# Weights of a hybrid streaming encoder laid out in DRAM block by block

**Profile.** One profiled execution on the slowest core, in us unless ns is written; L12 is line 12 of the kernel. 1 busy time (PEld: TensorE's weight loads), 2 busy tenths in 40 slices (PEclk: granted clock), 3 DMA queues, 4 the chain that ended last, 5 costly groups with the idle time before them and its releaser, 6 DMA issues.

```text
span 1230.6 us, 20615 instructions; the slowest of 8 cores (1226.2 to 1230.6 us)
## 1 busy us (share of the span) xinstructions
PE 1055.1 (86%) x6640; PEld 535.8 (44%) x6748; DVE 590.8 (48%) x922; ACT 680.5 (55%) x1519; POOL 100.6 (8%) x152
## 2 busy tenths in 40 slices
PE   3947855666998688999999789998998899999997
PEld 1424633232445434444446344443455444444443
DVE  2352477624455655252439657065547752362214
ACT  3442567445656746644438775454459862457334
POOL 1011000010010000001010001101000000000000
PEclk9967967887998789999999899998999999999999
DMA  9969774196799735557799989999975235348451
GB/s 175 206 79 151 130 163 95 44 169 156 154 177 201 188 104 84 155 90 108 225 207 233 223 201 195 213 259 221 331 242 179 79 112 182 127 140 284 156 172 68
DMA packets 94359, 205.44 MB, mean 167 GB/s; under 512 B 10450, under 2 KB 68736, under 8 KB 83088
## 3 DMA queue, kind: packets, MB, share of 16 engines
q0 software_dynamic: 72032, 148.04, 55.5%
q1 hardware_dynamic: 22224, 56.09, 15.6%
HBM read 211.20 MB, written 49.54 MB: 212 GB/s over the span
## 4 chain that ended last, share of the span: by engine, by line
PE 61%; ACT 11%; DMA 10%; issue 8%; DVE 8%; SPq 1%; ACTq 0%; DVEq 0%; another core or an unknown queue 0%; POOLq 0%
PE p_PB L867 16%; PE p_PB L1117 12%; PE p_PA L867 11%; PE p_PA L873 11%; DMA s_ring<-wup 4%; PE p_PA L1117 2%; PE p_PA L1024 2%; PE p_PA L987 2%; PE p_PT L930 2%; DMA copies<-s_ring 2%; ACT s_P L1272 2%; SPq L1858 1%; DMA s_U<-s_mixT 1%; ACT s_tCB L1405 1%; PE p_PB L873 1%
## 5 line engine op out<-in xcount | busy, mean ns | idle before, releaser
L867 PE MATMUL p_PB<-s_hnB,s_ring 128*128 128x512 bf16 (+1 forms) x1058 | 241.5, 379 | 8.5 <-DMA s_ring<-wup 4.2
L1117 PE MATMUL p_PB<-s_ring,s_hid 128*128 128x512 bf16 x873 | 203.5, 383 | 6.5 <-ACT s_hid L1407 3.4
L867 PEld LDWEIGHTS p_PB<-s_hnB,s_ring 128*128 128x128 bf16 x1088 | 106.4, 99 | 124.8 <-issue 14.8
L867 PE MATMUL p_PA<-s_UV,s_ring 128*128 128x512 bf16 x624 | 144.6, 389 | 3.2 <-DVE s_UV L1492 2.0
L1405 ACT ACTIVATE s_tCB<-p_PB 128x512 f32<-128x512 f32 (+1 forms) x160 | 82.1, 513 | 109.0 <-PE p_PB L867 104.8
L1765 DVE TENSOR_TENSOR s_acc<-s_acc,p_PB 128x512 f32<-128x512 f32 x84 | 56.6, 684 | 167.6 <-PE p_PB L1117 167.1
L1117 PEld LDWEIGHTS p_PB<-s_ring,s_hid 128*128 128x128 bf16 x896 | 86.9, 99 | 107.8 <-issue 10.8
L873 PE MATMUL p_PA<-s_ring,s_mixT 128*128 128x512 bf16 x498 | 117.0, 387 | 4.6 <-DVE s_xt L1746 2.1
L867 PEld LDWEIGHTS p_PA<-s_UV,s_ring 128*128 128x128 bf16 x640 | 63.6, 100 | 80.1 <-issue 14.8
L987 PE MATMUL p_PA<-s_UV,s_KR 128*128 128x256 bf16 x320 | 63.0, 298 | 33.3 <-ACT s_P L1269 17.6
L1407 ACT ACTIVATE s_hid<-s_tCB 128x512 bf16<-128x512 f32 x128 | 80.6, 630 | 12.0 <-ACT s_tCB L1405 0.4
(11 more groups left out here) (245 smaller groups left out, 1417.9 us busy)
## 6 DMA issues: line engine op xcount, KB each, us to landing
s_ring<-copies POOLq DMA_DIRECT2D x60, 1024.0 KB, 7.4
copies<-s_ring POOLq DMA_DIRECT2D x27, 1024.0 KB, 15.2
s_ring<-wup POOLq DMA_DIRECT2D x16, 1024.0 KB, 15.0
s_ring<-wdn POOLq DMA_DIRECT2D x16, 1024.0 KB, 17.6
s_ring<-w_in POOLq DMA_DIRECT2D x10, 1024.0 KB, 18.3
s_xt<-xh SPq DMA_DIRECT2D x16, 512.0 KB, 9.3
y<-s_acc SPq DMA_DIRECT2D x14, 512.0 KB, 5.3
s_gbc<-gpost SPq DMA_DIRECT2D x12, 512.0 KB, 10.8
```

The costliest lines, as they stand in the source:

```text
L867: m = mm(out[:, 0:n], lhsT=w[:, kc, oc * 128:(oc + 1) * 128], rhs=src[:, kc, c0:c0 + n], start=(kc == 0), stop=(kc == 7))
L1117: m = mm(out[0:r, :], lhsT=hidden(g)[:, (8 * c + kc) % 12, ti * 128:ti * 128 + r], rhs=w[:, kc, :], start=(kc == 0 and (c == 0 or not whol ...
```

**Timings so far.**

| what | value |
|---|---|
| median of 3 runs | 1232.44 us |
| span of the profiled execution, slowest of 8 cores | 1230.6 us (cores 1226.2 to 1230.6) |
| TensorE (PE) busy | 1055.1 us, 86% |
| ScalarE (ACT) busy | 680.5 us, 55% |
| VectorE (DVE) busy | 590.8 us, 48% |
| DMA packets | 94,359, of them 68,736 under 2 KB |
| software_dynamic queue (GpSimd's) | 72,032 packets, 148.04 MB, 55.5% of 16 engines |
| hardware_dynamic queue (SyncE's) | 22,224 packets, 56.09 MB, 15.6% |
| mean granted TensorE clock, core 4 | 0.929 |

**Reference program.**

```python
def in_proj(xn, w_in):                       # w_in (1024, 2560)
    z = xn @ w_in
    q, k, v, ga, gb = jnp.split(z, [512, 1024, 1536, 2048], axis=-1)
    return heads(q), heads(k), heads(v), ga * jax.nn.sigmoid(gb)

def merge_out(a, c, g_attn_out, g_conv_out, w_out):      # w_out (1024, 1024)
    return jnp.concatenate([rms_norm(a, g_attn_out), rms_norm(c, g_conv_out)], axis=-1) @ w_out

def mem_attn(hn, mk, mv, wq, wo):            # mk, mv = mn @ wk, mn @ wv; all (1024, 1024)
    q = (hn @ wq).reshape(B, T, MEM_HEADS, MEM_HEAD_DIM)
    ...
    return o @ wo

def sq_relu_mlp(hn, w_up, w_down):           # (1024, 4096), (4096, 1024)
    return jnp.square(jax.nn.relu(hn @ w_up)) @ w_down

xp = xp + rms_norm(merge_out(...), g_mix_post)
xp = xp + rms_norm(mem_attn(rms_norm(xp, g_mem_pre), ...), g_mem_post)
xp = xp + rms_norm(sq_relu_mlp(rms_norm(xp, g_ffn_pre), w_up, w_down), g_ffn_post)
```

**Change tried.** The host packs all eight weight matrices into one float32 tensor `wts` of 31 blocks x 128 partitions x 4096 words. Block b holds, for partition p, the eight rows kc*128 + p of the block's 512 columns one after the other. A load of a block then reads 16 KB in a row for a partition, where it read eight pieces of 2 KB that stood a whole row of the matrix apart. The values that arrive in SBUF, the order of the loads, their waits, the ring and the copies are as before.

```diff
+WEIGHTS = (["q", "k", "v", "ga", "gb"] + ["%s%d" % (w, n) for w in ("wout", "wq", "wk", "wv", "wo") for n in range(2)]
+           + ["up%d" % c for c in range(8)] + ["dn%d%d" % (c, half) for c in range(4) for half in range(2)])
...
-    w_in = dt_in("w_in", [D, 2560]).ap()
-    w_out = dt_in("w_out", [D, D]).ap()
...
-    wup = dt_in("wup", [D, 4096]).ap()
-    wdn = dt_in("wdn", [4096, D]).ap()
+    wts = dt_in("wts", [len(WEIGHTS), 128, 4096]).ap()
...
-    def kview(w, c0):
-        return w.rearrange("(kc p) c -> p kc c", p=128)[:, :, c0:c0 + 512]
...
     def block_source(w):
-        if w in W_IN:
-            return kview(w_in, W_IN[w])
...
-        return kview(W_SQ[w[:2]], int(w[2]) * 512)
+        return wts[WEIGHTS.index(w)]
...
                     if source_of(g, w) == "copy":
                         load(out=ring[n][:].rearrange("p a b -> p (a b)"), in_=copy_of[w]).then_inc(ring_sem[n], 16)
                     else:
-                        load(out=ring[n][:], in_=block_source(w)).then_inc(ring_sem[n], 16)
+                        load(out=ring[n][:].rearrange("p a b -> p (a b)"), in_=block_source(w)).then_inc(ring_sem[n], 16)
...
+def _blocks(weights):
+
+    tiled = []
+    for w in weights:
+        rows, cols = w.shape
+        b = w.reshape(rows // D, 8, 128, cols // 512, 512).transpose(0, 3, 2, 1, 4)
+        tiled.append(b.reshape(-1, 128, 4096))
+    return np.ascontiguousarray(np.concatenate(tiled, axis=0))
```

More of the change, by code:

```diff
@@ L656, in build @@
     sc = dt_out("sc", [30, 512]).ap()
-    def kview(w, c0):
-        return w.rearrange("(kc p) c -> p kc c", p=128)[:, :, c0:c0 + 512]
-    W_IN = {"q": 0, "k": 512, "v": 1024, "ga": 1536, "gb": 2048}
-    W_SQ = {"wk": wk, "wv": wv, "wq": wq, "wo": wo}
     copies = nc.dram_tensor("copies", [len(SAVED), 128, 4096], BF16, kind="Internal").ap()
@@ L2013 @@
     common = {
-        "mem": f(mem_prompt)[0], "w_in": f(w_in)[0], "w_out": f(w_out)[0], "wq": f(w_mem_q)[0], "wk": f(w_mem_k)[0],
-        "wv": f(w_mem_v)[0], "wo": f(w_mem_o)[0], "wup": f(w_ffn_up)[0], "wdn": f(w_ffn_down)[0],
+        "mem": f(mem_prompt)[0], "wts": _blocks([f(w)[0] for w in (w_in, w_out, w_mem_q, w_mem_k, w_mem_v, w_mem_o, w_ffn_up,
+                                                                  w_ffn_down)]),
         "gfm": np.ascontiguousarray(gfm), "gac": np.ascontiguousarray(gac), "wdw": wdw, "bdw": bdw,
```

**After the run.** The kernel now needs 3.5% more time.

The changed kernel took 1277.15 us in the median against 1233.1 us for the kernel before, runs taken together on one chip: a ratio of 1.035, with a 95% interval of 1.0301 to 1.0399. Runs in which one die had a lower clock are left out of every ratio here, while medians of all runs include some, so the ratio is the number to use. The profiled execution took 1279.73 us, with a span of 1278.7 us on core 7 (cores 1260.8 to 1278.7 us).

The account below looks back on a forecast made before the run. The prediction took TensorE, busy 86% of the span, to bound the kernel. From 1232.4 us it took off 4.2 (wup wait) and 3 (x rows), added 3 (start): 1228.2 us, given as 1228, range 1217 to 1241 us.

Parts of the forecast that it names:

- The start: Before TensorE begins, x tiles wait longer behind weight packets eight times as large; charged as 3 us lost.
- TensorE begins 8 to 10 us later: At the start, long weight packets hold the DMA engines and nothing gives the delay back; ends near 1239 us.
- The convolution's rows: Small transfers before the convolution, named only as possibly held back by long weight packets; no term in the sum.
- the strongest way to the other side: Queues alternate by packet, delaying the start and the convolution's small transfers; near 1239 us; chance of slower 0.25.
- The load of x rows in the second stage: A 9.10 us load on the second stage's chain, with queues full; expected to save 3 us as weights occupy engines less.
- The wait of 4.2 us for a block of wup: Projection matmuls waited 4.2 us for a block of weights wup; all of it was expected to go.
- the forecast of 3 to 5 us sooner: Each changed weight load, 15.0 us for wup, was expected to land some 3 to 5 us earlier, little on the path.
- The count of 50 loads: The change was said to act on 50 loads of blocks from the float32 weights and nothing else.

**Why the prediction was wrong.**

The forecast was 1228 us, slightly faster, with a range of 1217 to 1241 us; the kernel took 1277.15 us, 3.5% more.

**The main cause.** A load of weights as 128 packets of 8 KB, where it was 1,024 packets of 1 KB, makes each turn of that queue on a DMA engine nearly six times as long (0.139 us before, about 0.79 us after, between 8 and 14 us of the span). The two queues take turns packet by packet (681 packets of weights beside 681 of the other queue from 5 to 43 us), and the transfers of the other queue that TensorE waits for pay for every turn. With the new layout kept and only the pieces cut back to 512 words the kernel took 1233.14 us, a ratio of 0.9995 (0.9958 to 1.0033) to the kernel before: the whole loss is in the length of the packets and none in the layout.

**The start, charged with 3 us: the term that was mis-sized.** The prediction had named the right mechanism, x tiles (the input rows, which must land before TensorE can begin) that wait behind longer weight packets, and then charged 3 us, a figure that it hadn't worked out. The first projection began at 43.60 us and not at 23.93 us, 19.7 us later. Its own numbers would have given it: an x tile is 8 packets on each engine, and 1 KB took 0.115 us, so a packet of 8 KB takes up to 0.9 us; at one turn for each x packet, which itself took 0.14 us, a tile needs up to 8 x (0.9 + 0.14) = 8.3 us, and four tiles 33 us, where all four had landed by 17 us. In the changed kernel the last of the four landed at 38.0 us. Even the way in which it was to go wrong, "TensorE begins 8 to 10 us later", was half of what came. Making the weights wait until the x tiles had landed brought the projection back to 25.23 us with all packets long, and shortening the first five loads alone brought it to 23.21 us.

**The convolution's rows: left out of the sum.** The prediction mentioned the small transfers of the convolution's shifted rows only in its sentence on the strongest way to the other side, and put them at nothing in the sum without a reason. They were the second half of the loss: TensorE's wait for them went from 14.5 to 38.3 us on the slowest core (30.1 to 38.3 us over all cores), and their landing time in the profiled cores from 6.1 to 12.6 us in the middle. Each is only 34 KB, but 16 of them stand in one queue, and their packets take turns with the weights: between 396 and 406 us 198 of their queue's packets went beside 197 of the weights', which held the engines for 95.0% of the time. With 12 of the 52 weight loads long, those issued shortly before or during these transfers, the kernel took 1251.01 us (ratio 1.0127) and TensorE waited 37.8 us for the rows; with those 12 and the first five short and the other 35 long the wait was 13.1 us and the ratio 1.0093.

**The load of x rows in the second stage, taken as 3 us shorter: wrong in sign.** The load on the chain went from 9.10 to 12.14 us, and with the new layout and short pieces its counterpart took 8.89 us. The reasoning was that weights which occupy the engines for less leave more for the others. The first half is true: the weights' queue held 49.4% of the engines' time instead of 55.5%. The second failed for this load, which paid in turns (256 packets beside 252 of the weights' queue between 307 and 318 us). It is one load: the middle of all twelve of this kind moved from 7.7 to 7.4 us only.

**The wait of 4.2 us for a block of wup, taken to go: right.** It is gone from TensorE's waits. The loads landed in 13.8 us, against 15.0 to 18.3 us for the three sources with the most loads in the kernel before; the forecast of 3 to 5 us sooner was about right against the longer of these and too high against the 15.0 us that it started from. Reloads of copies, which have the same packets of 8 KB, landed in 7.2 us, so shortening the list of packets closed little of that gap. It was worth little, as was said, since TensorE hardly ever waited for weights.

**The count of 50 loads** was off by two; there are 52. Nothing in the sum hung on it.

**What stays open.** The start and the 12 loads near the convolution's rows account for all but about 11 us (ratio 1.0093 with both short). The loads and stores of x and y rows elsewhere are the likely rest: with both short a load of ys rows (the sample stream's, 64 KB, 10.9 us in the kernel before) still took 20.58 us on the chain, beside a long weight load, and in the same stretch TensorE waited 9.2 us for exponentials of ScalarE, where the longest such wait before was 5.2 us. This was read from the trace and not isolated by a run, and what held the exponentials up was not followed.

The Trainium skill, page "DMA: Bandwidth & Descriptors", section "Queues, rings and completion order", says that each DMA engine goes round between the queues that have work and switches only at the end of a packet. The traces agree with the first part: between 8 and 14 us, with both queues full, they moved 302 and 297 packets (weights first) with weight packets of 1 KB, 160 and 155 with 4 KB, and 111 and 113 with 8 KB. The same section gives a packet of typically 9 to 17 descriptors, drained whole before a switch. Read with each packet of the profile as one descriptor, such a train would have left the x tiles as far apart with 4 KB packets (16 on an engine for a block) as with 8 KB; measured were 4.9 to 5.1 us against 7.3 to 8.1 us, and the measurement decides.

The same page, section "Latency and other measured facts", tells of copies between HBM tensors that run slower when the rows of neighbouring partitions lie a large power of two apart, measured from 512 KiB up. In these weight loads they lay 16 KB apart or less before, and 16 KB after, so that case does not arise. What did lie 2 MB apart in wup before were the eight pieces of one partition, and the change of layout alone, which put them side by side, moved nothing here (ratio 0.9995).

**What to carry to other kernels.**

Long packets made the bulk loads cheaper here (about 0.79 us for 8 KB against 8 x 0.139 = 1.11 us) and made the transfers beside them wait. Before merging pieces, look up which small or urgent transfers run beside the load, and reckon each of their packets with one whole packet of the other queue for as long as that queue has work. If TensorE waits 4 us in 1,230 for the bulk stream, there is hardly anything for faster bulk loads to win. Where long packets are wanted all the same, first let the urgent transfer land, or keep short packets for just the loads that meet it: delaying the bulk loads by 12 us at the start cost the first projection 1.3 us, and meeting them cost 19.7 us.

**What the runs showed that was not expected.**

- The fairness between the two queues is by count of packets, whatever their length. In the same 6 us SyncE's queue got 297 packets through beside weight packets of 1 KB, 155 beside 4 KB and 113 beside 8 KB, and each time the weights' queue moved as many within 4%. It held for packets of 1 KB in SyncE's queue too (198 beside 197 of 8 KB), so there the weights had 95.0% of the engines.
- Eight times the length of a packet is nearly six times its time on an engine (0.139 us for 1 KB, 0.425 us for 4 KB, about 0.79 us for 8 KB as they land, each converted from twice as many bytes of float32). That saving was real, and it was the smaller effect by far.
- Of 52 loads, 17 made almost three quarters of the loss (ratio 1.035 with all long, 1.0093 with those 17 short).
